# Last expert's rows finished alone and scattered over the output, with the other rows normed as plain tiles

## The edit

The one-hot matmuls and the split of the last y go. The eight tiles of x_mid are squared, normed and stored as they are after expert 14. Two of them (tiles 0 and 1) come by GpSimd's queue into two buffers of their own, and are squared, rooted and normed among the last expert's splits; the other six come into raw buffers by SyncE, and are normed once the splits are over. The 128 rows of the last expert are gathered from x_mid into `xg`; at the end y times its weight is added, they are squared, rooted and normed as a ninth tile, and scattered over `out` after all eight stores have landed. `k` is the unit whose split has just been issued.

```diff
+        early = [store, early_sb]
+        EARLY = len(early)
+        OWN = NT
+        END_GROUPS = ((0, 2), (2, 4), (4, OWN + 1))
+        SQUARE_AT = {16: 0, 17: 1}
+        MEAN_AT, SQRT_AT, ROOT_AT = 18, 19, 20
+        NORM_AT = {21: 0, 23: 1}
...
 # SyncE, last expert
+                    for m in range(1, NT // 2):
+                        sp.wait_ge(w_split, UNITS * LAST + UNITS - RAW + m)
+                        sp.dma_start(raw[X_RAW[m]][:].rearrange("p (c n) -> p c n", c=2),
+                                     x_mid[2 * m * P:2 * (m + 1) * P, :].rearrange("(c p) n -> p c n", p=P)
+                                     ).then_inc(x_in[EARLY + m - 1], 16)
...
 # GpSimd, last expert
+                    pool.wait_ge(x_turned, 2 * EXPERTS)
+                    pool.indirect_dma_start(xg[:], None, x_mid, bass.IndirectOffsetOnAxis(ap=token_next[:, 0:1], axis=0)
+                                            ).then_inc(gathered, 16)
+                    pool.dma_start(gain_row[:], norm_final.unsqueeze(0).to_broadcast([P, D])).then_inc(gain_in, 16)
+                    for t in range(EARLY):
+                        pool.dma_start(x_tile(t), x_mid[t * P:(t + 1) * P, :]).then_inc(x_in[t], 16)
+                    for t in range(EARLY):
+                        pool.wait_ge(normed, t + 1)
+                        pool.dma_start(out[0, t * P:(t + 1) * P, :], x_tile(t)).then_inc(early_stored, 16)
                     return
...
+            pool.wait_ge(early_stored, 16 * EARLY)
+            pool.wait_ge(out_stored, 16 * (NT - EARLY))
+            pool.wait_ge(own_normed, 1)
+            pool.indirect_dma_start(out[0], bass.IndirectOffsetOnAxis(ap=token_next[:, 0:1], axis=0), xg[:], None
+                                    ).then_inc(own_placed, 16)
+            pool.wait_ge(own_placed, 16)
...
 # ScalarE, last expert, after the split of unit k
+                    if last and k in SQUARE_AT:
+                        square_rows(SQUARE_AT[k])
+                    if last and k == SQRT_AT:
+                        root(0)
+                    if last and k == UNITS - 2:
+                        nc.scalar.activation(act_idle[:], cst[:, C_EPS:C_EPS + 1], ACT.Sqrt)
+                if last:
+                    square_rows(2)
+                    square_rows(3)
+                    root(1)
+                    for t in range(4, OWN + 1):
+                        square_rows(t)
+                    root(2)
+                    return
...
 # VectorE, last expert, after the split of unit k
+                    if last and k == MEAN_AT:
+                        mean_of_rows(0)
+                    if last and k == ROOT_AT:
+                        root_of_rows(0)
+                    if last and k in NORM_AT:
+                        norm_row(NORM_AT[k])
...
 # VectorE, after the splits
+            mean_of_rows(1)
             root_of_rows(1)
+            norm_row(2)
+            norm_row(3)
+            dve.wait_ge(gathered, 16 * EXPERTS + 16)
+            dve.wait_ge(unit_done, PARTS + UNITS * EXPERTS)
+            halves = xg[:].rearrange("p (h n) -> p h n", h=2)
+            nc.vector.scalar_tensor_tensor(out=halves, in0=y_ps[:], scalar=weight[:, LAST:LAST + 1], in1=halves,
+                                           op0=ALU.mult, op1=ALU.add).then_inc(own_added, 1)
+            mean_of_rows(2)
+            root_of_rows(2)
+            for t in range(4, NT):
+                norm_row(t)
+            nc.vector.scalar_tensor_tensor(out=xg[:], in0=xg[:], scalar=stat[:, 2, OWN:OWN + 1], in1=gain_row[:],
+                                           op0=ALU.mult, op1=ALU.mult).then_inc(own_normed, 1)
...
 # TensorE, after the loop: put_row and sum_row of all tiles are gone
-            put_row(1)
...
-            sum_row(7)
```

More of the change, by code:

```diff
@@ L1654, in mixer, with experts @@
     return stored
-def experts(nc, sems, mid_stored, affinity, consts, cst, x_mid, h_mid, w_gate, w_up, w_down, norm_final, out):
+def experts(nc, sems, mid_stored, affinity, store, cst, x_mid, h_mid, w_gate, w_up, w_down, norm_final, out):
     WIDE = (1024, 1024, 768)
@@ L1719, in experts @@
         token_next = sb("token_next", [P, 1], U32)
-        own_token = sb("own_token", [P, 1])
-        stat = sb("stat", [P, 5, NT])
+        stat = sb("stat", [P, 5, NT + 1])
+        early_sb = sb("early", [P, D])
+        squares = sb("squares", [P, D])
         idle = sb("idle", [P, 2])
+        act_idle = sb("act_idle", [P, 1])
         pool_idle = sb("pool_idle", [P, 2])
@@ L1729, in experts @@
         LAST = EXPERTS - 1
[L1730 to L1743, removed]
+        X_RAW = [None] + [(UNITS - RAW + m) % RAW for m in range(NT // 2 - 1)]
+        gain_row = y_sb
+        early = [store, early_sb]
[5 more added lines that the diff above has]
+        NORM_AT = {21: 0, 23: 1}
         def x_tile(t):
-            return raw[X_RAW[t // 2]][:, (t % 2) * D:(t % 2) * D + D]
+            return early[t][:] if t < EARLY else raw[X_RAW[t // 2]][:, (t % 2) * D:(t % 2) * D + D]
         raw_in = [sem(f"raw_in{s}") for s in range(RAW)]
@@ L1770, in experts @@
         carried = sem("carried")
-        x_in = [sem(f"x_in{m}") for m in range(NT // 2)]
+        x_in = [sem(f"x_in{t}") for t in range(EARLY)] + [sem(f"x_in{m}") for m in range(EARLY, NT, 2)]
         gain_in = sem("gain_in")
[L1773 to L1777, removed]
         squared = sem("squared")
@@ L1781, in experts @@
         normed = sem("normed")
+        early_stored = sem("early_stored")
         out_stored = sem("out_stored")
+        own_added = sem("own_added")
+        own_normed = sem("own_normed")
+        own_placed = sem("own_placed")
         ident = cst[:, C_IDENT:C_IDENT + P]
@@ L1824, in body @@
                     load(e + (k + RAW) // UNITS, (k + RAW) % UNITS)
-            loop(sp, body)
[L1828 to L1836, removed]
+                if last:
[4 more added lines that the diff above has]
+                                     ).then_inc(x_in[EARLY + m - 1], 16)
+            loop(sp, body)
+            for t in range(EARLY, NT):
                 sp.wait_ge(normed, t + 1)
                 sp.dma_start(out[0, t * P:(t + 1) * P, :], x_tile(t)).then_inc(out_stored, 16)
-            sp.wait_ge(out_stored, 16 * NT)
+            sp.wait_ge(out_stored, 16 * (NT - EARLY))
         @block.gpsimd
@@ L1901, in _, with square_rows, root @@
                 x_part(0, u)
+            def square_rows(t):
+                if t < OWN:
+                    act.wait_ge(x_in[t if t < EARLY else EARLY + t // 2 - 1], 16)
+                else:
+                    act.wait_ge(own_added, 1)
+                if t:
+                    act.wait_ge(squared, t)
+                nc.scalar.activation(squares[:], x_tile(t) if t < OWN else xg[:], ACT.Square, accum_out=stat[:, 0, t:t + 1]
+                                     ).then_inc(squared, 1)
+            def root(g):
+                first, end = END_GROUPS[g]
+                act.wait_ge(meaned, g + 1)
+                nc.scalar.activation(stat[:, 1, first:end], stat[:, 3, first:end], ACT.Sqrt).then_inc(rooted, 1)
             def body(e, last):
@@ L1924, in body @@
                         split_high(e + 1, k - UNITS)
-                act.wait_ge(unit_done, PARTS + UNITS * e + UNITS)
[L1926 to L1930, removed]
+                    if last and k in SQUARE_AT:
[4 more added lines that the diff above has]
+                        nc.scalar.activation(act_idle[:], cst[:, C_EPS:C_EPS + 1], ACT.Sqrt)
+                if last:
+                    square_rows(2)
[5 more added lines that the diff above has]
+                    return
+                act.wait_ge(unit_done, PARTS + UNITS * e + UNITS)
                 act.wait_ge(y_free, e + 1)
@@ L1937, in _ @@
             loop(act, body)
[L1939 to L1954, removed]
         @block.vector
@@ L1998, in _, with mean_of_rows, root_of_rows, norm_row @@
                 x_part(0, u)
+            def mean_of_rows(g):
+                first, end = END_GROUPS[g]
+                dve.wait_ge(squared, end)
+                nc.vector.tensor_scalar(stat[:, 3, first:end], stat[:, 0, first:end], 1.0 / D, EPS, ALU.mult, ALU.add
+                                        ).then_inc(meaned, 1)
+            def root_of_rows(g):
+                at = slice(*END_GROUPS[g])
+                dve.wait_ge(rooted, g + 1)
+                inverse_root(nc, chain, stat[:, 2, at], stat[:, 1, at], stat[:, 3, at], stat[:, 4, at])
+            def norm_row(t):
+                if t == 0:
+                    dve.wait_ge(gain_in, 16)
+                nc.vector.scalar_tensor_tensor(out=x_tile(t), in0=x_tile(t), scalar=stat[:, 2, t:t + 1], in1=gain_row[:],
+                                               op0=ALU.mult, op1=ALU.mult).then_inc(normed, 1)
             def body(e, last):
@@ L2036, in _ @@
             loop(dve, body)
[L2038 to L2075, removed]
-            root_of_rows(1)
+            mean_of_rows(1)
```

(26 more changed lines are left out.)

## The program it belongs to

```python
def _rmsnorm(x, gain):
    xf = x.astype(jnp.float32)
    y = xf * lax.rsqrt(jnp.mean(xf * xf, axis=-1, keepdims=True) + NORM_EPS)
    return (y * gain.astype(jnp.float32)).astype(x.dtype)

def _expert_choice_moe(h, w_router, w_gate, w_up, w_down):
    ...
    gate, idx = lax.top_k(jnp.swapaxes(affinity, 1, 2), capacity)
    xg = jax.vmap(lambda hb, ib: hb[ib])(h, idx)
    act = jax.nn.silu(jnp.einsum('becd,edf->becf', xg, w_gate)) * jnp.einsum('becd,edf->becf', xg, w_up)
    y = jnp.einsum('becf,efd->becd', act, w_down) * gate[..., None].astype(h.dtype)
    return jax.vmap(lambda ib, yb: jnp.zeros((s, d), yb.dtype).at[ib.reshape(-1)].add(yb.reshape(-1, d)))(idx, y)
...
        x = x + _expert_choice_moe(h, w_router[l], w_gate[l], w_up[l], w_down[l])
    return _rmsnorm(x, norm_final)
```

## Baseline

| | |
|---|---|
| median of 3 runs | 2811.39 us (2811.1 to 2813.41) |
| profiled execution | 2812.21 us, span 2810.4 us |
| PE busy | 2718.4 us (97%) |
| DVE busy | 1921.0 us (68%) |
| ACT busy | 1612.5 us (57%) |
| POOL busy | 216.1 us (8%) |

### Its profile

One profiled execution on the slowest core, in us unless ns is written; L12 is line 12 of the kernel. 1 busy time (PEld: TensorE's weight loads), 2 busy tenths in 40 slices (PEclk: granted clock), 3 DMA queues, 4 the chain that ended last, 5 costly groups with the idle time before them and its releaser, 6 DMA issues.

```text
span 2810.4 us, 36884 instructions
## 1 busy us (share of the span) xinstructions
PE 2718.4 (97%) x13562; PEld 2332.1 (83%) x13562; DVE 1921.0 (68%) x1931; ACT 1612.5 (57%) x1470; POOL 216.1 (8%) x234
## 2 busy tenths in 40 slices
PE   7999999999999999948999999999999999999997
PEld 6888888888888888836888888888888888888886
DVE  6534425454554234367889888988898889888986
ACT  6232234353442322326777787778777777777774
POOL 0011010100101111000000000000000000000000
PEclk8999999999999999978999999999999999999998
DMA  3123251521525443257999999999999999999995
GB/s 120 49 98 73 63 100 38 98 75 53 105 57 125 97 101 129 100 217 278 384 381 377 385 384 379 377 384 385 380 372 388 385 379 373 384 389 379 374 377 213
DMA packets 253731, 688.98 MB, mean 245 GB/s; under 512 B 18412, under 2 KB 76012, under 8 KB 253648
## 3 DMA queue, kind: packets, MB, share of 16 engines
q1 hardware_dynamic: 228816, 624.69, 59.6%
q0 software_dynamic: 24832, 63.13, 10.5%
HBM read 633.77 MB, written 54.00 MB: 245 GB/s over the span
## 4 chain that ended last, share of the span: by engine, by line
PE 54%; DVE 2%; DMA 0%; ACT 0%; issue 0%; DVEq 0%; POOLq 0%; ACTq 0%
PE e_gate_ps L2153 17%; PE e_up_ps L2153 17%; PE e_y_ps L2133 17%; PE e_turn L2109 1%; PE e_turn L2093 1%; DVE e_top_at L1975 0%; DVE e_top L1974 0%; DMA e_xg<-h_mid,e_token_next 0%; DVE e_raw L2068 0%; DVE e_silu L1977 0%; DVE e_act L1977 0%; DVE e_raw L2055 0%; ACT e_y L1949 0%; PE e_y_ps L2166 0%; PE e_gate_ps L2172 0%
## 5 line engine op out<-in xcount | busy, mean ns | idle before, releaser
L1963 DVE TENSOR_TENSOR e_part<-e_raw,e_part 128x2048 fp32r<-128x2048 f32 (+2 forms) x576 | 1196.8, 2111 | 181.4 <-ACT e_part L1891 180.1
L1891 ACT ACTIVATE e_part<-e_raw 128x2048 fp32r<-128x2048 f32 (+2 forms) x576 | 1009.1, 1773 | 313.9 <-PE e_y_ps L2133 171.2
L105 PE MATMUL m_proj<-m_hT,m_w_part 128*128 128x512 f32 (+1 forms) x2352 | 557.1, 394 | 4.9 <-DVE m_hT L888 3.1
L105 PEld LDWEIGHTS m_proj<-m_hT,m_w_part 128*128 128x128 f32 (+1 forms) x2352 | 440.3, 188 | 98.6 <-DVE m_hT L888 3.7
L2133 PE MATMUL e_y_ps<-e_part,e_actT 128*128 128x512 f32 x2112 | 497.6, 392 | 0.0
L2153 PE MATMUL e_gate_ps<-e_part,e_xgT 128*128 128x512 f32 (+1 forms) x2304 | 496.0, 373 | 1.5 <-DVE e_xgT L1968 1.5
L2153 PE MATMUL e_up_ps<-e_part,e_xgT 128*128 128x512 f32 (+1 forms) x2304 | 489.0, 371 | 0.0
L2153 PEld LDWEIGHTS e_gate_ps<-e_part,e_xgT 128*128 128x128 f32 x2304 | 422.5, 188 | 62.6 <-issue 1.9
L2153 PEld LDWEIGHTS e_up_ps<-e_part,e_xgT 128*128 128x128 f32 x2304 | 421.6, 188 | 59.9
L2133 PEld LDWEIGHTS e_y_ps<-e_part,e_actT 128*128 128x128 f32 x2112 | 392.7, 188 | 79.3
L868 DVE TENSOR_TENSOR m_w_part<-m_w_raw,m_w_part 128x1024 fp32r<-128x1024 f32 (+1 forms) x93 | 112.8, 1218 | 144.3 <-ACT m_w_part L541 144.2
(11 more groups left out here) (283 smaller groups left out, 1854.7 us busy)
## 6 DMA issues: line engine op xcount, KB each, us to landing
e_raw<-in_w_down_dram SPq DMA_DIRECT2D x160, 1024.0 KB, 7.4
e_raw<-in_w_gate_dram SPq DMA_DIRECT2D x128, 1024.0 KB, 7.9
e_raw<-in_w_up_dram SPq DMA_DIRECT2D x128, 1024.0 KB, 8.7
e_raw<-in_w_gate_dram SPq DMA_DIRECT2D x64, 768.0 KB, 8.8
e_raw<-in_w_up_dram SPq DMA_DIRECT2D x64, 768.0 KB, 6.1
m_w_raw<-in_w_in_dram SPq DMA_DIRECT2D x64, 512.0 KB, 4.7
ret_sum<-m_stage POOLq DMA_DIRECT2D x64, 256.0 KB, 4.9
gla_sum<-m_stage POOLq DMA_DIRECT2D x64, 256.0 KB, 4.8
```

Of the source, the lines that this page charges most:

```text
L105: last = nc.tensor.matmul(out, x_at(x[xi], kc), w_at(w[wi], kc), start=start and kc == 0 and (xi, wi) == (0, 0), stop=stop and kc == chunk ...
L1891: nc.scalar.activation(part[k % PARTS][0][:, 0:size(k)], raw[k % RAW][:, 0:size(k)], ACT.Copy).then_inc(w_high, 1)
L1963: nc.vector.tensor_tensor(part[k % PARTS][1][:, 0:size(k)], raw[k % RAW][:, 0:size(k)], part[k % PARTS][0][:, 0:size(k)], ALU.subtract).th ...
```

## Measured

The edit hardly moved the run time (-0.45%).

| | before | after |
|---|---|---|
| median | 2812.48 us (2811.1 to 2813.66, 5 runs) | 2799.66 us (2798.3 to 2801.77, 5 runs) |
| span of the profiled execution | 2810.4 us | 2800.0 us |
| end of the last expert's last matmul in it | 2778.05 | 2780.33 |
| from there to the end (the tail) | 32.35 us | 19.67 us |

The ratio after to before is 0.9955, with a 95% interval of 0.9941 to 0.997: 12.8 us less by the medians. The tail alone is 12.68 us shorter. The two spans differ by less, 10.4 us, because the profiled execution of after reached the changed code later. The eight matmuls that turn the last expert's gathered rows of h_mid begin at 2676.18 before and at 2678.06 after, and GpSimd's first changed instruction only follows at 2704. The offset is 1.88 us there, and still 1.89 when the last 60 matmuls begin (2764.15 and 2766.04).

A forecast was written before the change was run, and what follows sets the result against it. TensorE was taken to bound the kernel until the last matmul, then a serial tail. The tail's cut from 32.3 to 18 us saves 14.3, less 1 of stalled matmuls: 13.3, giving 2798 us, range 2793.5 to 2803.

The forecast's parts named there:

- the serial tail behind the last expert's last matmul: From the last expert's last matmul to the span's end: 18 us in place of 32.3, a saving of 14.3.
- the scatter's term: At the program's end, after the last plain store: 6 us for the scatter, without traffic or add, and 0.4 to close.
- The links between matmul and store: In the tail: own add 1.28, square about 1.25, mean, root and inverse 1.45, four norms 4.8, last plain store 2.8.
- The order behind the stores: At the tail's end: the scatter has to wait for the last plain store, so its 6 us follow the store's 2.8.
- The stall ahead of the tail: Ahead of the last matmul's end: one microsecond of stalled matmuls, from some 4.8 us more on VectorE and 5 on ScalarE.
- The extra transfers: While weights still stream: about 3 MB more, which the nine raw buffers should hide.
- The way to a slower kernel: Last expert: 8 us of DMA and 4.8 of VectorE time become stalls, scatter takes 10; loss 2.5, 2814 us; slower: 0.03.

## Review

### Why the prediction was right, and where its terms were off

**The outcome.** The forecast was 2798 us, from 2793.5 to 2803, and faster. The measured time is 2799.66 us against 2812.48, a gain of 12.8 us where 13.3 had been summed. The main cause is the one that it named: the serial tail behind the last expert's last matmul went from 32.35 to 19.67 us, by 12.68 us. The rest of the program did not get faster: 0.39 us of stalled matmuls came in ahead of the tail. By the two traces that is 12.29 us net, and the medians' 12.8 agrees with it within the interval of the ratio (8.4 to 16.6 us). That the total came within 2 us of the forecast is in part luck, since two errors in the scatter's term cancelled for the most part.

**Where the 12.68 us come from.** Two parts share them. With all eight norms put behind the last matmul, and the one-hot matmuls and row adds still gone, the tail was 25.55 us and the time 2805.47 us (ratio to before 0.9975, interval 0.9966 to 0.9985). So replacing the one-hot chain by one add, one square and a scatter, with the eight tiles' squares ahead of the last matmul and one root group in place of two, is worth 6.80 us net. The one-hot chain, up to and with the last add of the first group, had been 12.75 us of the tail, and the scatter with the close of the program put 7.7 us back. Norming four of the eight tiles ahead is worth 5.88 us more, which is four norms of 1.2 us and 1.1 us less wait for the last store. From the traces before and after, the links are as follows; these rows of the timeline of before bound those of the one-hot chain and of the last squares:

```profile
2789.60 1.28 DVE L2055 TENSOR_TENSOR e_raw<-e_raw,e_turn 128x512 f32<-128x512 f32 x2 [3.20 <-PE e_turn L2172]
2790.80 0.16 DVE L2062 TENSOR_SCALAR e_stat<-e_stat 128x4 f32<-128x4 f32 x1
...
2797.03 1.28 DVE L2055 TENSOR_TENSOR e_raw<-e_raw,e_turn 128x512 f32<-128x512 f32 x2
...
2798.34 1.06 ACT L1949 ACTIVATE e_y<-e_raw 128x1024 f32<-128x1024 f32 x1 [4.89 <-DVE e_raw L2055]
```

| link of the tail, us | before | after |
|---|---|---|
| split of y and one-hot matmuls, up to the last add of the first group | 11.55 | none |
| that add; first root group and its four norms | 1.20 + 6.23 | none (ahead of the last matmul) |
| last adds before the squares, or own add with its wait | 1.31 | 1.43 |
| squares that the last root waits for | 2.42 | 1.18 |
| last root group | 1.45 | 1.47 |
| its four tile norms | 4.87 | 4.90 |
| store of the last tile (before: and close) | 3.32 | 2.92 |
| scatter: wake, issue to landing, close | none | 0.81 + 3.40 + 3.56 |

**The links between matmul and store** (own add, its square, the root group, four norms, the last plain store) had been priced by rows of before at 1.3, 1.25, 1.45, 4.8 and 2.8, together 11.6. They measured 1.43, 1.18, 1.47, 4.90 and 2.92, together 11.9. A norm of 128 by 1024 took 1.28 us in both kernels, and a square 1.02 to 1.07, so these rows carried over.

**The scatter was mis-sized.** The step was 6 us for the scatter and 0.4 to close: 6.4 us from the last store's landing to the end. It measured 7.77. The transfer was shorter than thought, 3.40 from issue to landing, where the scatters of the earlier experts, under full weight traffic and with an add, had taken 10.1. Traffic by itself makes such a difference. The first two rows are GpSimd's plain store of tile 0, with neither an add nor scattered rows: among the weight loads of the changed kernel, and behind them in the kernel with all norms after the last matmul. The third row is the gather of an expert's rows among the weight loads of the kernel before, without an add:

```profile
out_dram<-store POOLq DMA_DIRECT2D x1, 512.0 KB, 7.1
...
out_dram<-store POOLq DMA_DIRECT2D x1, 512.0 KB, 2.9
...
e_xg<-h_mid,e_token_next POOLq DMA_INDIRECT x2, 9.1
```

A scatter with an add and no traffic was not run, so the add's own share is not shown. Beside the shorter transfer two links stand that the sum did not have: 0.81 for GpSimd to start after its wait, and GpSimd's drain of 3.17 at the end of the program, inside a close of 3.56. The transfer was priced 2.60 us too long and the other two links 3.97 too short, so 1.37 us was missing in all; that it was no more is luck. With the scatter left out, the tail was still 15.49 us and GpSimd still drained for 3.09, so the drain is not the scatter's. In the kernel before, where SyncE waited last and GpSimd had long drained, the close was 0.3 us. With SyncE waiting for the scatter's landing in GpSimd's place, the tail was 17.93 us: GpSimd's drain then began earlier, but still ended last. For the transfer, the Trainium skill's page "DMA: Bandwidth & Descriptors" (Anatomy of one DMA — SWDGE (gpsimd) path) fits 2.0 us and the bytes at 436 GB/s for a transfer from GpSimd; an estimate by that page is 3.2 us for 512 KB, and the trace's 3.4 agrees.

**The order behind the stores** was in the sum, as a scatter that waits for the last store. It is real and small: with the scatter sent to other memory and not held back, the tail was 17.88 us, 1.8 less.

**The stall ahead of the tail had the right sign, and came with the table loads.** The prediction took 1 us of stalled matmuls, for 4.8 us more on VectorE and 5 us more on ScalarE. The last 60 matmuls took 14.29 us where they had taken 13.90, so 0.39 us. It came with the table loads among ScalarE's share: the root of tiles 0 and 1 calls in another table, and Silu then has to call back its own. Here is VectorE's row of before, and then the timeline of the changed kernel:

```profile
2752.19 8.57 DVE L1963 TENSOR_TENSOR e_part<-e_raw,e_part 128x1536 fp32r<-128x1536 f32 x4 [0.96 <-ACT e_part L1891]
```

```profile
2751.34 1.28 ACT L1937 ACT_TABLE_LOAD   x1
...
2752.64 0.82 ACT L1937 ACTIVATE e_silu<-e_gate_ps 128x768 f32<-128x768 f32 x1
...
2754.86 8.50 DVE L1982 TENSOR_TENSOR e_part<-e_raw,e_part 128x1536 fp32r<-128x1536 f32 x4 [1.62 <-ACT e_part L1902]
...
2770.75 1.02 DVE L2049 TENSOR_TENSOR e_actT<-e_turn,e_actT 128x512 fp32r<-128x512 f32 x2
...
2771.88 8.03 PEld L2151 LDWEIGHTS e_y_ps<-e_part,e_actT 128*128 128x128 f32 x36 [0.53 <-issue]
```

VectorE waits 1.62 us there for ScalarE's high parts, where it had waited 0.96. From 2754.86 to 2771.77 it is busy for 16.86 of 16.91 us, so the delay stays in its work up to the low part of the turned activations (L2049), which ends at 2771.77, some 0.7 us later against the matmuls than before. That is what the chain that ended last names ahead of TensorE's next matmul: after 24 of the 60, the weight loads stood idle for 0.53 us. With a copy in place of that root, and all of VectorE's early norms kept, the 60 matmuls took 13.89 us again. So the stall needs the loads; whether it also needs the norms is not shown. The Trainium skill's page "ScalarE: Activation LUTs" (What ACT_TABLE_LOAD costs) counts 1.28 us for the load and about 1.38 us more for a drain at each switch; the trace has the 1.28, but here the next activation starts 0.02 us after the load and the load 0.02 us after the split before it, so the measurement stands against the second figure.

**The extra transfers** of about 3 MB were hidden, as forecast: the DMA engines moved 408 GB/s from 2720 to 2760 in place of 363, and TensorE was busy for all of that stretch at full clock. The way to a slower kernel, in which transfers and splits fall behind and cost 12.8 us, asked for stalls that came to 0.39 us.

### What to carry to other kernels

Price a tail link by link, from rows of the same shape; here those terms held to a tenth of a microsecond or two. A duration taken under traffic doesn't carry over to a quiet moment (7.1 us against 2.9 for the same plain store), and an engine that is made to wait last brings its own close with it: look at the end-of-block rows of the engine that will end the program. When small work is put among an engine's idle moments, count what it does to that engine's state (here two table loads) and not only its length.

### What the runs showed of the hardware

GpSimd's drain at the end of its program took 2.59 us before, 3.17 after, 3.09 with no transfer of its own issued in the last 40 us, and 5.20 when it began before its last scatter's issue work was done. SyncE's took 0.007 in the runs shown here. From the last wait to the end it was 3.56 us with GpSimd as the engine that waits last, and 0.3 us before, with SyncE. Handing the last wait alone to SyncE, with GpSimd's scatter still just ahead of the end, gave back 1.74 us. From the end of its wait to the start of its instruction, GpSimd took 0.81 us for the last scatter (2792.23 to 2793.04) and 0.30 us for the plain store of tile 0 (2742.50 to 2742.80).
